# Routing of a two-layer mixture of experts: other selection operations, transposes and fillers moved, first ring slot refilled in halves

### What is the reference?

```python
def hier_moe(u, w_group, b_group, w_inner, b_inner, w1, w3, w2):
    x = u.reshape(-1, D_MODEL)
    g_logits = x @ w_group + b_group                       # 4 groups
    g_prob = jax.nn.softmax(g_logits, axis=-1)
    g_sel = jnp.argmax(g_logits, axis=-1)
    g_w = jnp.take_along_axis(g_prob, g_sel[:, None], axis=1)
    in_logits = jnp.einsum('td,dge->tge', x, w_inner) + b_inner     # 8 experts in each group
    in_sel = jnp.take_along_axis(in_logits, g_sel[:, None, None], axis=1)[:, 0]
    vals, idx = lax.top_k(in_sel, 2)
    gate = jax.nn.softmax(vals, axis=-1) * g_w
    expert_id = g_sel[:, None] * EXPERTS_PER_GROUP + idx
    return moe_experts(x, expert_id, gate, w1, w3, w2)

# moe_experts, for each of 32 experts on the rows assigned to it:
#     hmid = silu(xblk @ w1[e]) * (xblk @ w3[e]);  y = hmid @ w2[e]
# w1, w3: 1024 x 512, w2: 512 x 1024, float32
```

### What was edited?

The logits stand with the 32 inner ones first and the 4 group logits behind them, followed by four very negative numbers, so that the group's maximum is taken in place. The inner logits of the groups not chosen get -1e30 added instead of being multiplied by 0 and summed over the groups; maximum and index are taken over all 32, and the index is the expert. The mask of valid rows is gone; the counting matmuls read 8 rows of the third tile instead. The selection matrices of the first four experts are made by comparing slot numbers with the ranks in PSUM and multiplying by the assignment. The gates are computed after that. The squares of the last 128 columns are summed by matmuls of their own instead of an addition on VectorE. All six transposes stand ahead of the counting matmuls (four did), with four filler products instead of eight, and two more further down are gone. ScalarE copies the sample rows (the last two) with the others, ahead of the exponentials. The first ring slot is refilled in two halves, the first when expert 0 has read half of its weights. The wait for one small table is merged with that for the others.

```diff
-def expert_up(pe, s, up, xT, bank, ready=None):
+def expert_up(pe, s, up, xT, bank, ready=None, read=None):
...
+        if read is not None and k == DC // 2 - 1:
+            last.then_inc(read.sem, 1)
...
             first_up(sp, s, io, layer, 2)
-            sp.wait_ge(s.up_done.sem, s.up_done.at(1))
-            first_up(sp, s, io, layer, UPS)
+            for half, read in enumerate((s.half_read, s.up_done)):
+                sp.wait_ge(read.sem, read.at(1))
+                load_up_half(sp, s, io, UPS, layer * E + UPS, half, s.up_in[0].sem)
...
             routed(pe, s, layer, DC - 1).then_inc(s.pe.sem, 1)
+            pe.wait_ge(s.summed.sem, s.summed.at(0))
+            for i, (t0, n) in enumerate(TILES):
+                pe.matmul(s.ps[0:n, 1, i:i + 1], s.rstd[:, t0:t0 + n], s.ones[:, 0:1], start=(i == 0), stop=False)
+            pe.wait_ge(s.squared.sem, s.squared.at(1))
+            for i in (2, 0, 1):
+                t0, n = TILES[i]
+                last = pe.matmul(s.ps[0:n, 1, i:i + 1], square[:, t0:t0 + n], s.ones[:, 0:1], start=False,
+                                 stop=(i == 1))
+            last.then_inc(s.sums.sem, 1)
             turn(pe, s, g0, groups[0][0])
-            pe.wait_ge(s.summed.sem, s.summed.at(1))
-            for i, (t0, n) in enumerate(TILES):
-                last = pe.matmul(s.ps[0:n, 1, i:i + 1], s.rstd[:, t0:t0 + n], s.ones[:, 0:1], start=True, stop=True)
-            last.then_inc(s.sums.sem, 1)
...
-            for k in range(1, 4):
+            for k in range(1, 6):
                 turn(pe, s, g0 + k, groups[k][0])
-            busy(pe, 8)
+            busy(pe, 4)
             pe.wait_ge(s.gated.sem, s.gated.at(2))
...
-            for k in range(4, 6):
-                turn(pe, s, g0 + k, groups[k][0])
...
-            busy(pe, 2)
             pe.wait_ge(s.first_sel.sem, s.first_sel.at(1))
             first_rows(pe, s, m, 0, 4).then_inc(s.first_mm.sem, 1)
...
-            expert_up(pe, s, up_view(s, 0), first_inputs(s)[:, :, P:P + SLOT], 0).then_inc(s.up_done.sem, 1)
+            expert_up(pe, s, up_view(s, 0), first_inputs(s)[:, :, P:P + SLOT], 0, read=s.half_read)\
+                .then_inc(s.up_done.sem, 1)
...
-            for k in range(4):
+            for k in range(6):
                 scaled_copy(act, k)
...
-            for k in range(4, 6):
-                scaled_copy(act, k)
...
-            V.tensor_tensor(s.rstd[:], s.rstd[:], square, ALU.add).then_inc(s.summed.sem, 1)
...
-            link(V.tensor_copy(g8[:, :, 0:G], L[:, :, 0:G]))
             for i in range(3):
-                last = V.max(gmax[:, i, :], g8[:, i, :])
+                last = V.max(gmax[:, i, :], L[:, i, E:E + 8])
...
-                                 .broadcast_to([P, 3, G]), ALU.is_equal))
+                                 .broadcast_to([P, 3, G]), ALU.not_equal))
+            link(V.scalar_tensor_tensor(out=inner[:].rearrange("p t (g e) -> p t g e", e=EG),
+                                        in0=pick[:].rearrange("p t (g a) -> p t g a", a=1)
+                                        .broadcast_to([P, 3, G, EG]), scalar=NEG,
+                                        in1=L[:, :, 0:E].rearrange("p t (g e) -> p t g e", e=EG),
+                                        op0=ALU.mult, op1=ALU.add))
             for i in range(3):
-                last = V.tensor_tensor(inner[:, i], L[:, i, G:G + E].rearrange("p (g e) -> p g e", e=EG),
-                                       pick[:, i, :].rearrange("p (g a) -> p g a", a=1)
-                                       .broadcast_to([P, G, EG]), ALU.mult)
+                last = V.max(vmax[:, i, :], inner[:, i, :])
             link(last)
             for i in range(3):
-                last = V.tensor_reduce(s8[:, i, :], inner[:, i].rearrange("p g e -> p e g"), AX.X, ALU.add)
-            link(last)
-            for i in range(3):
-                last = V.max(vmax[:, i, :], s8[:, i, :])
-            link(last)
-            for i in range(3):
-                last = V.max_index(vidx[:, i, :], vmax[:, i, :], s8[:, i, :])
+                last = V.max_index(vidx[:, i, :], vmax[:, i, :], inner[:, i, :])
...
-            for k in range(2):
-                last = V.tensor_copy(ei[:, k, :], vidx[:, :, k:k + 1].rearrange("p t a -> p (t a)"))
-            link(last)
-            link(V.scalar_tensor_tensor(out=ei[:], in0=gsel[:].rearrange("p (a t) -> p a t", a=1)
-                                        .broadcast_to([P, 2, 3]), scalar=float(EG), in1=ei[:],
-                                        op0=ALU.mult, op1=ALU.add))
-            for k in range(2):
-                last = V.tensor_tensor(A[:, k], ei[:, k, :].rearrange("p (t a) -> p t a", a=1)
-                                       .broadcast_to([P, 3, E]),
-                                       col(s, "iota")[:, 0:E].rearrange("p (a e) -> p a e", a=1)
-                                       .broadcast_to([P, 3, E]), ALU.is_equal)
-            link(last)
-
-            link(V.tensor_tensor(A[:], A[:], col(s, "valid").rearrange("p (k t a) -> p k t a", k=1, a=1)
-                                 .broadcast_to([P, 2, 3, E]), ALU.mult))
+            link(V.tensor_copy(ei[:], vidx[:, :, 0:2].rearrange("p t k -> p k t")))
+            link(V.tensor_tensor(A[:].rearrange("p k t e -> p (k t) e"), ei[:].rearrange("p k (t a) -> p (k t) a", a=1)
+                                 .broadcast_to([P, 6, E]),
+                                 col(s, "iota")[:, 0:E].rearrange("p (a e) -> p a e", a=1)
+                                 .broadcast_to([P, 6, E]), ALU.is_equal))
             V.tensor_tensor(AA[:], A[:, 0], A[:, 1], ALU.add).then_inc(s.gated.sem, 1)
 
+            dve.wait_ge(s.pe.sem, s.pe.at(3))
+            ranks = s.ps[:, 1, 0:3 * E].rearrange("p (t e) -> p t e", e=E)
+            for first, n in ((0, 1), (1, FIXED - 1)):
+                sel = m.sel[:, :, P + SLOT * first:P + SLOT * (first + n)].rearrange("p t (e m) -> p t e m", m=SLOT)
+                slots = col(s, "iota")[:, 0:SLOT].rearrange("p (a b m) -> p a b m", a=1, b=1)\
+                    .broadcast_to([P, 3, n, SLOT])
+                rank, own = [x[:, :, first:first + n].rearrange("p t (e a) -> p t e a", a=1)
+                             .broadcast_to([P, 3, n, SLOT]) for x in (ranks, AA)]
+                link(V.tensor_tensor(sel, slots, rank, ALU.is_equal))
+                V.tensor_tensor(sel, sel, own, ALU.mult).then_inc((s.first_sel, s.sel_ready)[first].sem, 1)
             dve.wait_ge(s.acted.sem, s.acted.at(2))
...
-            link(V.scalar_tensor_tensor(out=early[:], in0=col(s, "iota")[:, FIXED:2 * FIXED]
-                                        .rearrange("p (a e) -> p a e", a=1).broadcast_to([P, 3, FIXED]),
-                                        scalar=float(SLOT), in1=ranks, op0=ALU.mult, op1=ALU.add))
-            link(V.scalar_tensor_tensor(out=early[:], in0=ranks, scalar=float(SLOT), in1=early[:],
-                                        op0=ALU.is_lt, op1=ALU.mult))
-            for k in range(2):
-                last = V.tensor_tensor(early_sum[:, k], A[:, k, :, 0:FIXED], early[:], ALU.mult)
-            link(last)
-            link(V.tensor_reduce(early_rel[:].rearrange("p (k t) -> p k t", k=2), early_sum[:], AX.X, ALU.add))
-            first = select(nc, s, m.sel[:, :, P:P + SLOT], early_rel, 0, P)
-            link(next(first))
-            next(first).then_inc(s.first_sel.sem, 1)
-            rest = select(nc, s, m.sel[:, :, P + SLOT:WIDE], early_rel, 0, P + SLOT)
-            link(next(rest))
-            next(rest).then_inc(s.sel_ready.sem, 1)
```

More of the change, by code:

```diff
@@ L206, in setup_state @@
     s.ordered = Count(ctx, nc, "ordered")
+    s.half_read = Count(ctx, nc, "half_read")
     s.first_sel = Count(ctx, nc, "first_sel")
@@ L223, in setup_state @@
     s.vec_in = Count(ctx, nc, "vec_in")
-    s.gain_in = Count(ctx, nc, "gain_in")
     s.const_in = Count(ctx, nc, "const_in")
@@ L514, in _ @@
                 for dst, src in (
[L515 to L518, removed]
+                        (s.router[:, i, :, E:E + G], io["w_group"][i].rearrange("(k p) g -> p k g", p=P)),
+                        (s.router[:, i, :, 0:E], io["w_inner"][i].rearrange("(k p) g e -> p k (g e)", p=P)),
+                        (s.rbias[:, i, E:E + G], io["b_group"][i:i + 1, :].broadcast_to([P, G])),
+                        (s.rbias[:, i, 0:E],
                          io["b_inner"][i:i + 1].rearrange("a g e -> a (g e)").broadcast_to([P, E]))):
@@ L524, in _ @@
                 sp.dma_start(s.gain[:], io["vectors"][a:a + 2 * DC].rearrange("(l r) q -> l (r q)", l=2)
-                             .rearrange("l (p c) -> p l c", c=DC)).then_inc(s.gain_in.sem, 16)
+                             .rearrange("l (p c) -> p l c", c=DC)).then_inc(s.small_in.sem, 16)
             sp.dma_start(io["out_conv_sample"][0, :, 0:CTX - 1, :], io["cache_conv"][0, :, 1:CTX, :])\
@@ L685, in _ @@
             move(4, blocks[0:8]).then_inc(s.conv_moved_act.sem, 1)
```

(60 more changed lines are left out.)

### What did one profiled run look like?

How to read it: one execution, slowest core, us unless ns; L and a number is a source line. 1 busy time by engine, 2 the same in 40 slices (tenths; PEclk the granted TensorE clock), 3 DMA queues, 4 the chain that set the end, 5 groups by cost and what they waited for, 6 DMA issues and landing times. The chain is left out here.

```text
span 1384.2 us, 26716 instructions
## 1 busy us (share of the span) xinstructions
PE 1127.8 (81%) x11529; PEld 698.0 (50%) x11529; DVE 517.3 (37%) x1395; ACT 315.9 (23%) x795; POOL 58.1 (4%) x84
## 2 busy tenths in 40 slices
PE   9999989758859676699979889989857859766697
PEld 7766645424425333368755457645524425433355
DVE  3883632212213122155766762642212212222145
ACT  4564321100101101133224540321100101101133
POOL 0110000000000000001011110000000000000000
PEclk9999999968969878899988899999978978888999
DMA  9545499999999999998033447599999999999990
GB/s 332 172 181 219 168 428 426 427 426 427 428 427 426 426 426 426 424 358 282 1 125 139 158 145 312 213 427 427 426 427 426 426 428 427 427 426 426 423 343 32
DMA packets 61679, 464.18 MB, mean 335 GB/s; under 512 B 17788, under 2 KB 29081, under 8 KB 34654
## 3 DMA queue, kind: packets, MB, share of 16 engines
q1 hardware_dynamic: 52414, 338.10, 59.8%
q0 software_dynamic: 8992, 123.74, 21.5%
q10 hardware_dynamic: 144, 0.52, 0.1%
HBM read 460.80 MB, written 2.49 MB: 335 GB/s over the span
## 5 line engine op out<-in xcount | busy, mean ns | idle before, releaser
L1040 PE MATMUL ps<-area,uT 128*32 128x256 f32 x2560 | 175.5, 436 | 94.6 <-DMA area<-in_w_exp_up_dram 94.6
L1040 PE MATMUL ps<-area,xsT 128*32 128x256 f32 x2048 | 151.8, 462 | 88.9 <-DMA area<-in_w_exp_up_dram 86.9
L1914 DVE TENSOR_TENSOR hidden<-silu,ps 128x128 f32<-128x128 f32 x72 | 20.7, 288 | 475.4 <-ACT silu L1764 473.4
L1040 PEld LDWEIGHTS ps<-area,uT 128*32 128x32 f32 x2560 | 89.8, 125 | 177.4 <-DMA area<-in_w_exp_up_dram 103.9
L1052 PE MATMUL ps<-area,hiddenT 128*32 128x256 f32 x2304 | 144.4, 392 | 22.5 <-issue 19.0
L1040 PEld LDWEIGHTS ps<-area,xsT 128*32 128x32 f32 x2048 | 77.0, 132 | 161.2 <-DMA area<-in_w_exp_up_dram 94.5
L1764 ACT ACTIVATE silu<-ps 128x128 f32<-128x128 f32 x72 | 19.9, 277 | 457.8 <-PE ps L1040 457.8
L1819 DVE COPY y<-ps 32x256 f32<-32x256 f32 x140 | 58.2, 416 | 176.6 <-PE ps L1052 174.7
L1052 PEld LDWEIGHTS ps<-area,hiddenT 128*32 128x32 f32 x2304 | 69.9, 111 | 86.7 <-issue 34.5
L1387 PE MATMUL ps<-sel,u_rows 128*128 128x256 f32 (+1 forms) x384 | 108.5, 408 | 1.9 <-ACT xsT L1724 1.9
L1750 ACT COPY y<-ps 32x256 f32<-32x256 f32 x140 | 51.2, 366 | 158.4 <-PE ps L1052 157.5
(11 more groups left out here) (420 smaller groups left out, 1305.3 us busy)
## 6 DMA issues: line engine op xcount, KB each, us to landing
area<-in_w_exp_gate_dram SPq DMA_DIRECT2D x62, 2048.0 KB, 27.0
area<-in_w_exp_up_dram SPq DMA_DIRECT2D x62, 2048.0 KB, 33.1
area<-in_w_exp_down_dram POOLq DMA_DIRECT2D x50, 2048.0 KB, 15.5
area<-in_w_exp_down_dram SPq DMA_DIRECT2D x12, 2048.0 KB, 21.9
area<-in_conv_w_in_dram SPq DMA_DIRECT2D x8, 1024.0 KB, 21.8
area<-in_w_ple_gate_dram SPq DMA_DIRECT2D x8, 1024.0 KB, 17.3
area<-in_conv_w_out_dram SPq DMA_DIRECT2D x1, 4096.0 KB, 26.3
area<-in_w_exp_gate_dram SPq DMA_DIRECT2D x4, 1024.0 KB, 25.0
```

The costliest lines, as they stand in the source:

```text
L1040: last = pe.matmul(s.ps[SLOT * j:SLOT * (j + 1), bank, 0:2 * P].rearrange("p (a f) -> p a f", a=2), xT[:, k, :], up[:, :, k, j * P:(j + 1) ...
```

### What were the times without the change?

| | |
|---|---|
| median of three runs | 1388.64 us (1388.15 to 1390.53) |
| span of the profiled execution | 1384.2 us |
| PE, DVE, ACT, POOL busy | 81%, 37%, 23%, 4% |
| read from HBM | 460.80 MB, mean 335 GB/s |

### What was predicted before the run?

Weight streaming at full DMA rate was taken to bound both expert stages, so the end follows its restart: 2.8 us (routing) plus 1.8 (halves) is 4.6 per layer, twice 9.2, giving 1379.5 us, 8 in 10 between 1377 and 1383.5.

### What happened to the run time?

Faster: a run takes 0.61% less time than it did.

| | before | after |
|---|---|---|
| median | 1388.15 us (1387.44 to 1390.53, 7 runs) | 1380.76 us (1372.96 to 1384.07, 7 runs) |
| ratio after/before | | 0.9939, interval 0.9918 to 0.9960 |
| span and time of the profiled execution | 1384.2 us | 1381.7 us, time 1383.37 us |

What follows compares the result with a forecast made beforehand.

Steps and rivals of the forecast that it cites:

- The main cause: Both expert stages: weights stream at full DMA rate, so the end follows the stream's restart, once in each of two layers.
- Start of the stream: First ring slot's refill, at 167.62 us before: 2.8 us earlier from routing plus 1.8 from halves, 4.6 per layer.
- terms for the routing: Routing ahead of the first row matmuls: VectorE chain, sum matmuls, path after the counts, gates; rows start some 3 us earlier.
- the chain on VectorE: VectorE up to the counting matmuls: reduce, mask product and links go, maxima slightly longer; about 1.4 us less.
- The extra sum matmuls: Six sum matmuls in place of three, ahead of the turned logits, give some 0.4 us back.
- first row matmuls: After the counts: two products replace seven small linked steps, transposes and two fillers go; about 1.1 us instead of 3.3.
- The gates: Now ahead of the turned inputs, perhaps 0.1 us off the earlier start of the row matmuls.
- Worth its whole length: Refill of the first ring slot: whatever brings its issue forward counts in full, in each layer; 4.6 us twice, 9.2 us.
- The refill in halves: First ring slot: refilling half after half of expert 0's products (3.6 us) starts 1.8 us earlier per layer.
- The strongest way to the other side: Routing: six fewer fillers drop the clock; row matmuls and expert 0's products (5.2 us) double, about 1390 us; slower 0.02.

### Why was the prediction right in time and sign, and where a step missed?

**The main cause holds.** The prediction said that the end follows the moment at which the weight stream restarts, once in each layer, and the time fell for that reason. The first refill of the ring comes 4.8 us earlier after the opening load of each expert stage (14.1 instead of 18.9 us; second layer 14.4 instead of 19.1), and the two stages, from that opening load to the last down product, are 3.4 and 3.4 to 3.9 us shorter where the clock held. That is about 7 us in all; the time fell by 7.4 us, from 1388.15 to 1380.76 (ratio 0.9939), and by 5.7 us in a second comparison (0.9959). The forecast was 9.2 us less, 1379.5 us, between 1377 and 1383.5.

**Start of the stream: right, with a slip in the sum.** The forecast was 2.8 us per layer from the routing and 1.8 from asking for half a slot after half of expert 0's work, 4.6 together; measured were 3.08 + 1.73 = 4.81. Its own terms for the routing, 1.4 - 0.4 + 2.2 (3.3 less 1.1) - 0.1, make 3.1 and not 2.8. The parts: the chain on VectorE from the scaled logits to the assignment lost 1.41 us (5.64 to 4.23 us; forecast 1.4). The extra sum matmuls gave back 0.25 us (forecast 0.4). From the start of the counting matmuls (how many rows each expert has ahead) to the first row matmuls (those that gather an expert's rows) it is 1.40 us instead of 3.33 (forecast 1.1); six linked steps made the first selection before, not seven. The gates, now computed ahead of the transposes of the gathered rows, cost nothing: VectorE was done 0.17 us before TensorE's first rows were.

**Neither half of the routing change does that alone.** With the new VectorE operations and sums but the old order on the other engines, and the slot refilled whole, the refill moved by only 0.3 us: eight fillers (products whose result nobody reads) and the late copies of the sample rows had become the later arrivals. With the new order but the old operations it came 5.0 us later and the one time taken was 1400.18 us against 1387.32. With both, and the slot refilled whole, it came 3.0 us earlier.

**"Worth its whole length": not here.** The prediction counted each microsecond of an earlier restart in full, and so made 9.2 us out of 4.6 per layer. The stages give 3.4 to 3.9 us of 4.8. The mechanism was right and the size was off at the far end of the stream. What was moved stays ahead by 4.1 to 4.6 us' worth of transfer until some 450 us after the opening load; the loss comes behind that, and in another way in each layer. In the second layer it is the clock: while the second-last expert's product runs, the granted clock is at 0.50 for a part of the time, and that part changes. Before and after:

```profile
1316.96 5.35 PE L1040 MATMUL ps<-area,uT 128*32 128x256 f32 x64 [3.37 <-DMA area<-in_w_exp_up_dram]
```

```profile
1313.36 6.27 PE L1040 MATMUL ps<-area,uT 128*32 128x256 f32 x64 [3.46 <-DMA area<-in_w_exp_up_dram]
```

It starts 4.7 us earlier in its stage (434.3 instead of 439.0 us from the slot-2 load) and takes 0.9 us longer, and behind it TensorE runs on to the end of the stage without a wait for DMA; the stage is 3.9 us shorter. The last pieces of the down weights landed 4.8 us earlier there (454.2 instead of 459.0 us from the slot-2 load), so the transfers kept the whole lead and the slower product took 0.9 us of it. In the second profile of the unchanged kernel that product took 6.1 us instead of 5.35, and its stage was 0.8 us longer with nothing changed. How much of a lead is lost here goes with how the clock falls: with six fillers more the changed kernel restarted 3.2 and 3.1 us earlier than the kernel before, the product took 5.35 us in both layers, and the stages were 3.1 and 3.2 us shorter, the whole lead. In the first layer the changed kernel has the clock at 1.00 there (the product takes 3.66 us) and is bound by the last pieces of the down weights. The last down product, before and after:

```profile
607.62 0.64 PE L1052 MATMUL ps<-area,hiddenT 128*32 128x256 f32 x8 [0.22 <-DMA area<-in_w_exp_down_dram]
```

```profile
604.20 0.64 PE L1054 MATMUL ps<-area,hiddenT 128*32 128x256 f32 x8 [0.68 <-DMA area<-in_w_exp_down_dram]
```

They land 3.4 us earlier, not 4.8. The load of the last down weights was asked for only 2.4 us earlier (578.96 instead of 581.38), but that isn't what sets it: counted from the slot-2 load the three profiles of the changed kernel asked for it at 430.3, 431.3 and 429.8 us, and its last piece landed at 455.5, 455.4 and 455.4. The first piece still came 4.3 us earlier than before (450.7 for 455.0), but the second followed 2.2 us behind it where the pieces before came 1.3 us apart. At that time loads for the next part are under way on the same queue; why the second piece comes late was not isolated.

**The refill in halves is worth less than forecast.** With it alone the restart was 1.72 us earlier, the stages 1.2 and 0.6 us shorter, and the time 1386.2 us against 1387.32 us (ratio 0.9994, interval 0.9983 to 1.0005), for a forecast of 1.8 us per layer. The second-last expert's product took 6.07 and 6.40 us there, against 5.06 and 5.35 before. With everything but it the restart was 3.0 us earlier and the stages 2.8 and 3.0 us shorter, about 6 us, but the time only 1386.7 us against 1387.79 us (0.9991, interval 0.9970 to 1.0012). This difference of some 5 us between stages and total stays open. One number bears on it: the mean granted clock of that kernel's twelve runs was 0.892, against 0.895 in the 23 of before. Over 46 runs of the unchanged kernel 0.001 less of clock goes with about 0.7 us more (correlation -0.63), which makes some 2.5 us of it, an estimate. Whether that lower clock belongs to the kernel or to those runs isn't shown.

**The strongest way to the other side is real.** It was that with fewer fillers the clock falls in the routing and makes the row matmuls and the first product take twice as long, for 1390 us. In six routing stages of the changed kernel that were profiled it happened once, with the same instructions: the clock went from 1.00 to 0.50, the refill was 3.0 us late and the stage 458.2 us long instead of 456. It cost 2.0 to 2.5 us of one stage, where the prediction had some 5 us in each layer. With the new order on the old, longer VectorE chain it happened in both stages, early in a wait of 2.48 us that followed one of 1.99 us and a few short matmuls. So with this order of TensorE's work the shorter chain is what makes it possible to leave the fillers out, and not in every execution. The Trainium skill, in "TensorE: Matmul & The Clock Gate", Part 1 (The HAM clock gate), says that the throttled state is the default and that activity releases it, and that the same kernel can show another number of slow matmuls from run to run; the traces agree, with 0.50 at the end of that wait of 2.48 us, and 1.00 in five stages of six with equal instructions.

**What the profile of one execution hid.** The first profile of the changed kernel was only 2.5 us shorter in span than that of before. Its stages were 7 us shorter, and the stretch between them was 4.5 us longer (274.2 instead of 269.7), at a lower clock. Three profiles of the unchanged kernel have 264.9 to 271.1 us in that stretch, three of the changed one 264.9 to 274.2. Take from the length TensorE's busy time times one minus the granted clock (summed over stretches of 2 us, from the load of w_dkv to the next slot-2 load), and 246 to 248 us are left in all six. So the lengths of that stretch say nothing on the change.

### What carries over to other kernels?

Cut the trace at events that both kernels have, and compare stretch by stretch: here the first stage repeated to 0.2 us while the stretch behind it varied by 9 us with the granted clock. A lead gained at the start of a long stream has to be followed to its last consumer, since a slower product behind a wait or the way in which the last pieces land can take a quarter of it, as here, or nothing, as with ten fillers. A shorter chain on one engine pays only when what other engines do ahead of the same join is shortened with it, and fillers can go only once the waits that they covered are short: without them the clock still fell in one routing stage of six.

### What did the runs show of the hardware that was not expected?

- The clock fell with an unchanged sequence of instructions and waits of only 0.29 and 0.73 us ahead of the row matmuls, in one of six stages (0.68, then 0.50); longer waits (1.18 and 0.99 us) in the three profiles of the kernel before, which has ten fillers around them, left it at 1.00 in all six of its stages.
- The clock behind a wait of about 3.4 us for weights is not one number: the same product took 5.35 us in one profile of the unchanged kernel and 6.10 us in another.
- In the first layer of all three profiles of the changed kernel TensorE stood still for 2.4 to 3.1 us between two matmuls of one product, with nothing in the trace that released it; the kernel before and the second layer have no such pause. What it is stays open.

```profile
553.30 1.07 PE L1040 MATMUL ps<-area,uT 128*32 128x256 f32 x6 [7.82 <-DMA area<-in_w_exp_up_dram]
557.36 5.39 PE L1040 MATMUL ps<-area,uT 128*32 128x256 f32 x58 [2.99 <-issue]
```

- MAX8 over 32 elements took 0.38 us for three, over 8 elements 0.30; one index search 0.18 us for 0.16. For the expert's maximum and its three searches, four times the elements cost about a tenth of a microsecond, less than the reduce in front of them that was saved (0.44 us).
